# Three more places for expert weights, and no weight transfer issued at the mixer's end

### Which function is being tuned?

```python
    x = x + jnp.concatenate([att, lru_out], axis=-1) @ w_out[l]
    h2 = rmsnorm(x, ffn_norm[l]).reshape(b * s, d)
    y = hierarchical_moe(h2, ...)      # w_gate, w_up: [32, 1024, 256], w_down: [32, 256, 1024]
    x = x + y.reshape(b, s, d)
return rmsnorm(x, final_norm)

# hierarchical_moe, for each group g of 8 experts
    hg = silu(einsum('nd,edf->nef', t, w_gate[g])) * einsum('nd,edf->nef', t, w_up[g])
    y = y + einsum('nef,efd->nd', hg * combine[:, g, :, None], w_down[g])
```

### What does the change do?

It does four things. The mixer's block no longer waits for its last product to issue five parts. The first two parts (gate and up of expert 0) go into memory of `e_gathered`, once, and are issued at the start of the experts' block. The mixer's parameters are laid out anew, so that 2048 neighbouring columns of them, used by the mixer alone, serve as a sixteenth rotating place. GpSimd's memset of the end of `e_gathered` waits for `gu` 0. So 16 places rotate beside two that are used once; ten parts (before: eleven, and the waiting five) are issued in the mixer, and parts 0, 1 and 12 to 17 in the experts' block, the two of them ahead of the final norm's row.

```diff
-M_EPS = M_SEL + 1024
+M_WA = M_SEL + 1024
+M_WX = M_WA + 512
+M_EPS = M_WX + 512
...
-M_WA = M_WR + 288
-M_WX = M_WA + 512
-M_SLOT = M_WX + 512
+M_SLOT = M_WR + 288
...
             W.issue(sp, len(STREAM) - 4)
-            EW.issue(sp, 3)
+            EW.issue(sp, range(2, 5))
             W.issue(sp, len(STREAM) - 2)
-            EW.issue(sp, OWN_PARTS)
+            EW.issue(sp, range(5, 2 + OWN_PARTS))
             W.issue(sp, len(STREAM))
             EW.issue_behind_stream(sp, W)
-            sp.wait_ge(*PS.ready(J("out", 1, 1)))
-            EW.issue(sp, OWN_PARTS + NHALF + LENT_PARTS)
...
+        self.at_start = len(self.place)
+        self.count_places = self.at_start + 3
...
+        for n in range(len(self.order)):
+            if n < 2:
+                place = self.at_start + 1 + n
+            elif n < 2 + self.at_start + 1:
+                place = n - 2
+            else:
+                place = self.place_of[n - self.at_start - 1]
...
+            if self.loads[n] > 1:
+                sp.wait_ge(*self.last_reader[n - self.at_start - 1])
...
+        once = XC[:].rearrange("p k s -> p (k s)")
+        EW.lend(par[:, M_SEL:M_SEL + PART], once[:, 0:PART], once[:, PART:2 * PART])
...
         def _(pool):
+            pool.wait_ge(*PT.ready(J("gu", 0)))
             pool.memset(XC[:, :, PLACES:], 0.0)
...
         def _(sp):
+            EW.issue(sp, (0, 1))
             sp.dma_start(fin[:], io["final_norm"].partition_broadcast(P)).then_inc(*sig.fin_in.dma())
-            EW.issue(sp, 6 * PAIRS)
+            EW.issue(sp, range(2 + OWN_PARTS + NHALF, 6 * PAIRS))
```

More of the change, by code:

```diff
@@ L2042, in __init__ @@
         self.place += [behind[:, n] for n in range(LENT_PARTS)]
-        self.landed = [ctx.enter_context(nc.semaphore(f"expert_part{i}_landed")) for i in range(len(self.place))]
+        self.at_start = len(self.place)
+        self.count_places = self.at_start + 3
+        self.landed = [ctx.enter_context(nc.semaphore(f"expert_part{i}_landed")) for i in range(self.count_places)]
         self.used = Signal(ctx, nc, "experts_used")
@@ L2048, in __init__, with lend, issue @@
         self.last_reader = {}
[L2049 to L2056, removed]
+        self.place_of, self.loads = [], []
+        for n in range(len(self.order)):
[5 more added lines that the diff above has]
+                place = self.place_of[n - self.at_start - 1]
+            self.loads.append(self.place_of.count(place) + 1)
+            self.place_of.append(place)
+    def lend(self, *places):
+        self.place += places
+        assert len(self.place) == self.count_places
+    def issue(self, sp, parts):
+        for n in parts:
+            place = self.place_of[n]
+            if self.loads[n] > 1:
+                sp.wait_ge(*self.last_reader[n - self.at_start - 1])
             i, part = self.order[n]
@@ L2059, in issue @@
                 .then_inc(self.landed[place], 16)
-        self.issued = upto
     def issue_behind_stream(self, sp, W):
@@ L2066, in issue_behind_stream @@
             sp.wait_ge(*W.last_reader[last])
-            self.issue(sp, OWN_PARTS + n + 1)
+            self.issue(sp, [2 + OWN_PARTS + n])
     def take(self, pe, i, part):
         n = self.index[i, part]
-        pe.wait_ge(self.landed[n % len(self.place)], 16 * (n // len(self.place) + 1))
-        raw = self.place[n % len(self.place)]
+        pe.wait_ge(self.landed[self.place_of[n]], 16 * self.loads[n])
+        raw = self.place[self.place_of[n]]
         return raw.rearrange("p (k c) -> p k c", c=D if part == 2 else 2 * FF)
@@ L2623, in _ @@
                     sp.wait_ge(*store.at(16 * len(stores)))
-                    EW.issue(sp, 6 * ROUNDS * PAIRS)
+                    EW.issue(sp, range(6 * PAIRS, 6 * ROUNDS * PAIRS))
                     final_stores(sp, 1)
```

### What does the profiler show before the change?

How to read it: one execution, slowest core, us unless ns; L and a number is a source line. 1 busy time by engine, 2 the same in 40 slices (tenths; PEclk the granted TensorE clock), 3 DMA queues, 4 the chain that set the end, 5 groups by cost and what they waited for, 6 DMA issues and landing times. The chain is left out here.

```text
span 1309.1 us, 19317 instructions
## 1 busy us (share of the span) xinstructions
PE 1263.6 (97%) x7782; PEld 965.9 (74%) x7782; DVE 675.4 (52%) x1243; ACT 571.9 (44%) x924; POOL 84.4 (6%) x117
## 2 busy tenths in 40 slices
PE   6999999999999999998999999999998989999996
PEld 2767778776778888878977888998787765555553
DVE  2313765485544344456576776757735555323223
ACT  2447434554682232327675557644456521111112
POOL 0000011141000000000000231000000001010100
PEclk9999999999999999999999999999989989999998
DMA  9624022224522152223432231355355358999994
GB/s 384 234 98 159 33 97 98 97 97 165 223 97 97 65 193 97 97 97 141 161 129 97 98 130 66 137 218 193 120 223 228 119 214 325 422 421 420 420 421 181
DMA packets 34656, 239.19 MB, mean 183 GB/s; under 512 B 4480, under 2 KB 4736, under 8 KB 6656
## 3 DMA queue, kind: packets, MB, share of 16 engines
q1 hardware_dynamic: 34560, 237.88, 46.9%
HBM read 236.81 MB, written 1.05 MB: 182 GB/s over the span
## 5 line engine op out<-in xcount | busy, mean ns | idle before, releaser
L241 DVE TENSOR_TENSOR pieces_lo<-weight_ring,pieces_hi 128x1024 fp32r<-128x1024 f32 x156 | 192.3, 1237 | 239.4 <-ACT pieces_hi L233 238.9
L259 PE MATMUL proj<-h_hi,pieces_hi 128*128 128x512 f32 (+1 forms) x800 | 283.6, 355 | 2.8 <-PEq L562 1.7
L261 PE MATMUL proj<-h_hi,pieces_lo 128*128 128x512 f32 (+1 forms) x800 | 276.0, 345 | 0.0
L260 PE MATMUL proj<-h_lo,pieces_hi 128*128 128x512 f32 (+1 forms) x800 | 274.9, 344 | 0.0
L233 ACT ACTIVATE pieces_hi<-weight_ring 128x1024 fp32r<-128x1024 f32 x156 | 163.4, 1053 | 140.2 <-PE score L261 96.6
L259 PEld LDWEIGHTS proj<-h_hi,pieces_hi 128*128 128x128 f32 x800 | 151.0, 189 | 30.1 <-issue 10.7
L260 PEld LDWEIGHTS proj<-h_lo,pieces_hi 128*128 128x128 f32 x800 | 151.4, 189 | 21.4 <-issue 2.2
L261 PEld LDWEIGHTS proj<-h_hi,pieces_lo 128*128 128x128 f32 x800 | 150.9, 189 | 19.6
L259 PE MATMUL score<-l_y_hi,pieces_hi 128*128 128x512 f32 (+1 forms) x192 | 65.2, 340 | 0.9 <-DVE l_merged L1441 0.7
L259 PE MATMUL proj<-pieces_hi,h_hi 128*128 128x512 f32 x160 | 65.1, 407 | 0.0
L261 PE MATMUL score<-l_y_hi,pieces_lo 128*128 128x512 f32 (+1 forms) x192 | 65.0, 338 | 0.0
(11 more groups left out here) (513 smaller groups left out, 2279.4 us busy)
## 6 DMA issues: line engine op xcount, KB each, us to landing
weight_ring<-in_stream SPq DMA_DIRECT2D x110, 1024.0 KB, 4.9
expert_parts<-in_experts SPq DMA_DIRECT2D x42, 1024.0 KB, 16.5
expert_parts_behind<-in_experts SPq DMA_DIRECT2D x30, 1024.0 KB, 16.6
weight_ring<-in_experts SPq DMA_DIRECT2D x24, 1024.0 KB, 15.0
l_rows<-in_rows SPq DMA_DIRECT2D x2, 768.0 KB, 16.3
l_y_attn<-in_ada_first SPq DMA_DIRECT2D x1, 1024.0 KB, 5.1
l_y_gla<-in_ada_first SPq DMA_DIRECT2D x1, 1024.0 KB, 7.2
l_y_sgu<-in_ada_first SPq DMA_DIRECT2D x1, 1024.0 KB, 8.1
```

The costliest lines, as they stand in the source:

```text
L241: eng.tensor_tensor(self.part(self.lo_ring[:, n % NPIECE, :], kind), self.raw(slot, c, kind), self.part(self.hi_ring[:, n % NPIECE, :], ki ...
L259: pe.matmul(out, sh, mh, start=start, stop=False)
L260: pe.matmul(out, sh, ml, start=False, stop=False)
L261: return pe.matmul(out, sl, mh, start=False, stop=stop)
```

### What were the times without the change?

| | |
|---|---|
| median of three runs | 1316.17 us |
| the profiled execution, its own time | 1310.89 us |
| its span | 1309.1 us |
| PE, PEld, DVE, ACT busy | 97%, 74%, 52%, 44% |
| granted TensorE clock, mean | 0.987 |
| DMA over the span; in the last sixth | 183 GB/s; some 420 GB/s |

### Faster or slower?

The kernel now needs 0.7% less time.

| | before | after |
|---|---|---|
| first comparison, median | 1315.85 us (4 runs, 1313.63 to 1317.44) | 1306.36 us (4 runs, 1305.31 to 1307.73) |
| ratio, 95% interval | | 0.993 (0.9911 to 0.9948) |
| second comparison, later | 1314.01 us (25 runs, 1309.35 to 1318.08) | 1307.05 us (8 runs, 1306.53 to 1308.31) |
| ratio, 95% interval | | 0.9955 (0.9938 to 0.9972) |
| span of the profiled execution | 1309.1 us | 1303.8 us |

The change makes the kernel faster by 9.2 us by the first ratio (1315.85 x 0.007; interval 6.8 to 11.7 us) and by 5.9 us by the second (1314.01 x 0.0045; 3.7 to 8.1 us), whose medians differ by 7.0 us; the two traces differ by 5.3 us.

A forecast was written before the change was run, and what follows sets the result against it. PE's pace of 13.07 us a pair and DMA's 15.0 us for six parts were taken to bound the experts; 1.7 us at the barrier plus 2.5 us from one more rotating place gave about 4.2 us, 1312.0 us, range 1309.0 to 1315.0.

The forecast's parts named there:

- The barrier: At the mixer's end SP issues until 1052.14 us, DVE is done at 1050.43; without those issues the experts begin 1.7 us earlier.
- DMA's lead: In the experts, 16 rotating places for 15 make DMA's last gapless stream one part shorter, 2.5 us.
- PE's own pace and DMA's end: At the experts' end DMA's end moves by 1.7 + 2.5 = 4.2 us, PE's by 1.7 + 2.6 = 4.3 us.
- Eight transfers through routing: Moving eight transfers into the experts' block costs nothing: they need some 21 us from 1051 us, two landing before `gu` 0.
- The slower routing or lower clock: Transfers through routing slow its short steps or lower its clock: 6 us lost against 4 gained, 1318 us; slower outcome's chance 0.05.
- From the sum to the time: For the whole kernel, about 4.2 us saved gives 1312.0 us, range 1309.0 to 1315.0; chance 0.52 of over 0.3% faster.

### Why was the prediction right in direction and too small?

The forecast was 1312.0 us (1309.0 to 1315.0), 4.2 us faster. Measured were 1306.36 us and, in a second comparison, 1307.05 us. The main cause is two savings of about equal size: the experts' block begins 1.84 us earlier, because SP no longer issues five transfers ahead of a barrier that all others wait for, and PE no longer waits 2.6 us for the last pairs' weights, because DMA has one more rotating place to run ahead into. Together these are 4.4 us in the traces (1.9 + 2.5, the means of two traces of each kernel). The times show more, 9.2 us in the first comparison and 5.9 us in the second, and for that excess no cause is shown.

**The barrier, 1.7 us: right.** The step read that the last add ended at 1050.43 us, SP's fifth issue at 1052.14 us, and PE began at 1052.59 us. Measured: from the last add's start to PE's first product 2.85 us before, 1.01 us after. With only the issues moved out of the mixer and nothing else it was 1.01 us too, and the kernel took 1310.71 us against 1313.32 us.

**DMA's lead, one part of 1 MB or 2.5 us: right.** The step said that the two places used once free nothing and that 16 rotating places for 15 make DMA's last uninterrupted stream one part shorter. Measured from `gu` 2 to `down` 14: 181.72 and 181.62 us in two traces before, 179.09 and 179.22 us in two after. The kernel after without the sixteenth rotating place, but with the two used once, had 181.86 us and took 1310.03 us against 1307.05 us. With the issues put back at the mixer's end and all places kept it was 179.11 us and 1309.8 us, against 1313.32 us for before. DMA ran at 420 GB/s in every one of these stretches. The Trainium skill, page "DMA: Bandwidth & Descriptors", section "Where 436 GB/s comes from", puts the ceiling of the 16 ports into SBUF at 435 GB/s, and says that for transfers from HBM a limit of some 358 GB/s a core binds. The 420 GB/s measured for these loads from HBM lie just under the first figure and go past the second. Since DMA ran at this pace without a gap, only what it had loaded in advance could bring its end forward.

**PE's own pace and DMA's end both allow the same 4.2 us: right in the trace.** PE's pace stayed at 13.07 us a pair ((1272.01 - 1102.04) / 13), and `down` 14 began as soon as the scatter before it was done. DMA ended some 4.5 us earlier than before; 1.16 us of this is chance from ahead of the mixer's end, 1.84 us the barrier and 2.3 us the shorter stream, less 0.89 us lost in routing and the first two pairs. A next place should bring little, as PE already waits for nothing at the end; no run has one.

**Eight transfers through routing cost nothing: right.** From PE's first product to `gu` 2 it took 51.56 and 52.44 us in two traces before, 52.45 and 52.44 us in two after, each with a mean granted clock of 0.83 from 1050 to 1070 us. Less PE's filler ahead of the ranks, whose time goes with the clock, it is 44.96 and 44.52 us before, 44.88 and 44.96 us after. The slower routing or lower clock that the prediction feared, at 6 us, did not come.

**From the sum to the time: wrong.** The step that failed took 1.7 + 2.5 us for the whole gain and set it against the median of before, 1316.17 us, with a range of 3 us to each side, as if nothing but the sum and a small error lay between. Measured were 9.2 us (6.8 to 11.7), an interval that leaves the sum out, and with 25 runs of before beside 8 of after 5.9 us (3.7 to 8.1), one that holds it. Part of the miss is the reference: in later comparisons the runs of before had medians of 1313.32, 1314.01 and 1313.47 us, some 2.5 us lower, and single times from 1309.2 to 1318.13 us; whether the three runs were a high draw or the chip differed is not known. Beside 1314.01 us the same sum gives 1309.8 us, and measured there were 1307.05 us. The rest of the miss is in the gain. Taken alone, the moved issues gained 2.5 us (0.9 to 4.1) and the places 2.9 us (0.7 to 5.3) by the ratios, 5.4 us in all, each a little more than its stretch in the traces. A term missing from the sum would be 1.7 us by the second ratio and at most 3.9 us; it was found neither in routing nor in the experts.

What it is stays open, but the times point to the longest executions. Where SP's five issues came ahead of the barrier with PE idle, 34 of 117 runs took over 1315 us: 29 of 93 of the kernel before, 3 of 12 with only the new layout, 2 of 12 with the issues put back. With the issues moved none of 36 did, and the slowest took 1312.32 us; with nothing else changed and 1.84 us saved, some 4 of 12 runs should have stayed above 1313.2 us. With four products of no use on PE at the barrier, before's median fell from 1313.47 to 1311.23 us and its highest time from 1317.74 to 1313.5 us, though the barrier came 0.9 us later, and with the issues put back the same products left no time above 1312.38 us (1315.57 us without). So PE's idle time at the barrier is the candidate for the rest, but this is not shown: no trace has such a gain, and none of the executions of 1315 us and more was traced. It is not the new layout of the parameters: alone it took 1313.61 us, ratio 0.9999.

### What carries over to other kernels?

An engine that is the last to a barrier because it still issues transfers delays all others, even when nobody needs the transfers yet (1.84 us here): look at which engine ends last there, and move the issues behind the barrier if the data has time. Where transfers ran without a gap to the end, one more buffer saved one transfer's time (2.5 us), once, and did so in the rotation; the two places used once for what is read first added nothing. Ask what binds next before adding another. Before a range is drawn around a small gain, ask how far single runs lie apart: three runs gave a median some 2.5 us above those of 23 to 29 later ones.

### What did the runs show of the hardware?

- Five issues of 1 MB each held SP for 2.38 to 2.58 us at the mixer's end in six traces, 0.5 us each, though a lone issue of this kind took 0.33 us. From the end of SP's last issue to PE's first product it was 0.44 to 0.45 us where SP came last.
- The same products ran at different clocks from one execution to the next, of the same kernel too. PE's filler ahead of the ranks (six products, twelve entries in the trace) took 5.23 us with only the issues moved, where the granted clock was 1.00 (2.4 GHz) all through, and 6.60 to 8.10 us in the nine others, in parts of which it was the lower level (1.2 GHz; mean clocks of 0.50 to 0.82 in the lowest 5 us between 1055 and 1065 us). The Trainium skill, page "TensorE: Matmul & The Clock Gate", part 1, section "What's actually happening", says that the gate's own period does not start with the kernel, so that the number of slow products varies between runs of one kernel. The traces agree, and here it reaches a stretch 950 to 1065 us into the kernel: PE's eight entries at some 957 us took 2.09 us in one trace of the kernel after and 3.77 us in the other. The filler alone varies by 2.9 us, as much as either saving. The chain's lines for it, with only the issues moved and with the issues back and PE busy:

```profile
1057.68 5.23 PE score L267 x12
...
1061.81 8.10 PE score L267 x12
```

- A mean clock over the kernel doesn't rank the times: the kernel after took 1306.65 us at 0.983 and 1308.14 us at 0.991. The start of the mixer's last add, 1045.10 to 1051.44 us over ten traces with no change of work ahead of it, says more.
